# Block-causal attention: the mask of each diagonal block moves from a VectorE write into the fifth score product

## The edit

The 64 zero rows of KR2 are filled with NEG times an indicator of the first chunk of each query block, shifted by one chunk of keys. The fifth product's stationary operand becomes QX, of which 64 rows are a copy of the head's rotary rows and the other 64 are the indicator itself, so that the product adds NEG (now -2^126) where the corner is. QX has four tiles used in turn; GpSimd fills the mask rows once, and a DMA of 64 rows x 512 elements per head, issued by SyncE, copies the rotary rows. TensorE waits for that copy ahead of a head's first score product. VectorE's write and drain are gone.

```diff
+        QX = [place(f"QX{i}", [P, S], FR, a)[0] for i, a in enumerate((bbr_at, bbr_at + 2048, at, diag_at))]
...
+            def rope_copy(h):
+                rows = slice(64 * (h % 2), 64 * (h % 2) + 64)
+                sp.wait_ge(s_mk, 2)
+                sp.wait_ge(s_rh, h // 2 + 2)
+                if h >= 4:
+                    sp.wait_ge(s_sc, 4 * (h - 4) + 4)
+                sp.dma_start(QX[h % 4][rows, :].bitcast(F32), QRS[rows, h, :].bitcast(F32)).then_inc(s_qx[h % 4], 16)
+
+            ROPE_COPY_AT = {FIRST["wo"]: (0, 1), FIRST["wo"] + 1: (2, 3, 4, 5), FIRST["wo"] + 2: (6, 7)}
+
             for b in range(4, FIRST["win"] + 4):
                 load(b)
                 if b == FIRST["uq"]:
                     tables()
                 if b in SWAP_AT:
                     swap(SWAP_AT[b])
+                for h in ROPE_COPY_AT.get(b, ()):
+                    rope_copy(h)
...
-            v.memset(KR2[0][64:128, :].bitcast(F32), 0.0)
-            v.memset(KR2[1][0:64, :].bitcast(F32), 0.0)
...
                 dve.wait_ge(s_sc, n + 1)
-                v.memset(bank[2 + n % 3][0:CHUNK, N - CHUNK:N], NEG)
-                v.drain()
                 v.tensor_reduce(MX[:, n:n + 1], bank[2 + n % 3][:, :N], AX.X, ALU.max, negate=True).then_inc(s_mx, 1)
...
+            pool.wait_ge(s_fc, 16)
+            pool.wait_ge(s_bc, NORMS.index("q") + 1)
+            for i in range(2):
+                rows = slice(64 - 64 * i, 128 - 64 * i)
+                g.memset(KR2[i][rows, 0:CHUNK].bitcast(F32), 0.0)
+                g.tensor_scalar(KR2[i][rows, CHUNK:], FIRST_CHUNKS[rows, 0:S - CHUNK], NEG, None, ALU.mult)
+                for t in (QX[i], QX[i + 2]):
+                    m = g.tensor_copy(t[rows, :], FIRST_CHUNKS[rows, :])
+                m.then_inc(s_mk, 1)
+                g.drain()
...
                 if qb == 0:
+                    pe.wait_ge(s_qx[h % 4], 16 * (h // 4 + 1))
                     pe.wait_ge(s_read["kq"], HEADS + h + 1)
                     pe.wait_ge(s_qr, h // 2 + 2)
...
                 mm(out, QRS[:, h, qs], KR1[:, :N], start=False, stop=False)
-                mm(out, QRS[:, h, qs], KR2[h % 2][:, :N], start=False, stop=True).then_inc(s_sc, 1)
+                mm(out, QX[h % 4][:, qs], KR2[h % 2][:, :N], start=False, stop=True).then_inc(s_sc, 1)
```

More of the change, by code:

```diff
@@ L51 @@
 PI_IN = 3.1415925
-NEG = -3.0e38
+NEG = -2.0 ** 126
 ALU = mybir.AluOpType
@@ L214, in build @@
         SQ = [keep(f"SQ{i}", [P, S]) for i in range(2)]
+        diag_at = base[0]
         DIAG = keep("DIAG", [P, TT, P])
@@ L249, in build @@
         PR_[TT - 1], attn_end = place("P3", [P, S], F32, at)
+        FIRST_CHUNKS, _ = place("FIRST_CHUNKS", [P, S], F32, attn_end - 2048)
         PT = [None, None]
@@ L288, in build @@
         CIN, at = place("CIN", [P, NQ, C], F32, at)
+        bbr_at = at
         BBR, at = place("BBR", [P, NQ, C], F32, at)
@@ L349, in build @@
         s_rq, s_rh, s_qr = sem("rope_turned"), sem("rope_hi"), sem("rope_halves")
+        s_fc, s_mk, s_qx = sem("first_chunks_loaded"), sem("mask_rows"), [sem(f"QX{i}_copied") for i in range(4)]
         s_den, s_b, s_bb, s_neg = sem("ssm_den"), sem("B_loaded"), sem("B_made"), sem("C_negated")
@@ L434, in _ @@
                 sp.dma_start(t[:], d[n]).then_inc(s_spar, 16)
+            sp.dma_start(FIRST_CHUNKS[:], d["first_chunks"]).then_inc(s_fc, 16)
             def spill(j):
@@ L2089 @@
     put("ident", np.eye(P, dtype=np.float32))
+    first = np.zeros((2, 64, TT, 2, CHUNK), np.float32)
+    for b in range(TT):
+        first[:, b, b, 0] = 1.0
+    put("first_chunks", first.reshape(P, S))
     cw = np.concatenate([a["ffn_conv_w"], a["ffn_conv_b"][:, None, :]], axis=1)
```

## The computation

```python
def block(args):
    qn, qr, i = args
    s = (jnp.einsum('bqhd,bkhd->bhqk', qn, k_nope)
         + jnp.einsum('bqhr,bkr->bhqk', qr, k_rope)).astype(jnp.float32) * scale
    q_chunk = (i * Q_BLOCK + jnp.arange(Q_BLOCK)) // CHUNK
    mask = key_chunk[None, :] <= q_chunk[:, None]
    s = jnp.where(mask[None, None], s, -jnp.inf)
    p = jax.nn.softmax(s, axis=-1).astype(v.dtype)
    return jnp.einsum('bhqk,bkhd->bqhd', p, v)
```

## Where the time went without the edit

| | before |
|---|---|
| time, median of three runs (lowest to highest) | 1116.41 us (1116.13 to 1116.67) |
| profiled execution: span, first to last instruction | 1114.4 us (its own time is not listed) |
| TensorE busy | 1102.0 us (99%) |
| VectorE busy | 787.2 us (71%) |
| ScalarE busy | 481.7 us (43%) |
| GpSimd busy | 57.2 us (5%) |
| mean granted TensorE clock | 0.998 |

### One profiled run, no edit

One profiled execution on the slowest core, in us unless ns is written; L12 is line 12 of the kernel. 1 busy time (PEld: TensorE's weight loads), 2 busy tenths in 40 slices (PEclk: granted clock), 3 DMA queues, 4 the chain that ended last, 5 costly groups with the idle time before them and its releaser, 6 DMA issues.

```text
span 1114.4 us, 14976 instructions
## 1 busy us (share of the span) xinstructions
PE 1102.0 (99%) x5712; PEld 912.4 (82%) x5712; DVE 787.2 (71%) x1201; ACT 481.7 (43%) x738; POOL 57.2 (5%) x154
## 2 busy tenths in 40 slices
PE   9999999999999999999999999999999999999997
PEld 6787778888888888888888888888888888888886
DVE  6868948688787788978868876447774477635674
ACT  6556744445324543344452344344442244413443
POOL 1371022000000000000000000000000000000000
PEclk9999999999999999999999999999999999999999
DMA  6331114233343333433378842222223222222222
GB/s 222 109 111 54 39 30 159 76 103 133 104 126 123 113 114 114 133 114 119 99 246 235 257 124 95 95 95 95 96 94 110 98 95 95 92 98 95 92 84 89
DMA packets 65510, 127.38 MB, mean 114 GB/s; under 512 B 22304, under 2 KB 34336, under 8 KB 65440
## 3 DMA queue, kind: packets, MB, share of 16 engines
q1 hardware_dynamic: 64144, 122.12, 34.7%
q0 software_dynamic: 1152, 4.19, 1.0%
q10 hardware_dynamic: 144, 0.13, 0.0%
HBM read 110.23 MB, written 14.88 MB: 112 GB/s over the span
## 4 chain that ended last, share of the span: by engine, by line
PE 92%; DVE 5%; DVEq 1%; issue 1%; DMA 0%; ACT 0%; ACTq 0%
PE bank L1654 28%; PE bank L1656 28%; PE bank L1655 28%; PE bank L2004 1%; PE bank L1993 1%; DVE MX L1165 1%; DVEq L1164 1%; DVE P L1173 1%; PE bank L1980 1%; PE bank L1918 1%; PE bank L1724 1%; PE bank L1910 0%; PE bank L1854 0%; PE bank L1944 0%; PE bank L1946 0%
## 5 line engine op out<-in xcount | busy, mean ns | idle before, releaser
L559 ACT ACTIVATE WH<-RAW 128x1024 fp32r<-128x1024 f32 (+1 forms) x178 | 183.7, 1033 | 368.3 <-PE bank L1656 346.2
L1654 PE MATMUL bank<-GH,WH 128*128 128x512 f32 x816 | 320.5, 393 | 0.0
L1656 PE MATMUL bank<-GH,WL 128*128 128x512 f32 x816 | 317.7, 389 | 0.0
L1655 PE MATMUL bank<-GL,WH 128*128 128x512 f32 x816 | 317.6, 389 | 0.0
L949 DVE TENSOR_TENSOR WL<-RAW,WH 128x1024 fp32r<-128x1024 f32 (+1 forms) x178 | 211.6, 1189 | 39.8 <-ACT WH L559 39.2
L1654 PE MATMUL bank<-AH,WH 128*128 128x512 f32 x570 | 223.4, 392 | 0.5 <-DVE RAWR L1127 0.5
L1656 PE MATMUL bank<-AH,WL 128*128 128x512 f32 x570 | 222.0, 389 | 0.0
L1655 PE MATMUL bank<-AL,WH 128*128 128x512 f32 x570 | 221.8, 389 | 0.0
L1654 PEld LDWEIGHTS bank<-GH,WH 128*128 128x128 f32 x816 | 153.2, 188 | 32.4 <-issue 0.7
L1655 PEld LDWEIGHTS bank<-GL,WH 128*128 128x128 f32 x816 | 153.2, 188 | 32.1 <-issue 0.7
L1656 PEld LDWEIGHTS bank<-GH,WL 128*128 128x128 f32 x816 | 153.1, 188 | 32.0
(11 more groups left out here) (290 smaller groups left out, 1001.2 us busy)
## 6 DMA issues: line engine op xcount, KB each, us to landing
RAW<-in_w_up SPq DMA_DIRECT2D x88, 512.0 KB, 3.7
RAW<-in_w_dn SPq DMA_DIRECT2D x32, 512.0 KB, 3.6
RAW<-in_w_glu SPq DMA_DIRECT2D x16, 512.0 KB, 3.7
RAW<-in_w_dn SPq DMA_DIRECT2D x16, 384.0 KB, 3.0
RAW<-in_w_wo SPq DMA_DIRECT2D x8, 512.0 KB, 3.7
od_scratch<-OO SPq DMA_DIRECT2D x8, 512.0 KB, 3.3
kd_scratch<-KT SPq DMA_DIRECT2D x8, 512.0 KB, 5.1
O<-od_scratch POOLq DMA_DIRECT2D x8, 512.0 KB, 6.0
```

Source lines behind the costliest of these rows:

```text
L559: act_(w_hi(b)[:, :n], RAW[b % RW][:, :n], ACT.Copy).then_inc(s_hi, 1)
L1654: mm(out, wh, hi_[:, k, :], start=start, stop=False)
L1655: mm(out, wh, lo_[:, k, :], start=False, stop=False)
L1656: return mm(out, wl, hi_[:, k, :], start=False, stop=stop)
```

## Expected

VectorE was taken to set the pace in attention, with TensorE close behind and full elsewhere; -4 us of shown gain and +4.6 us of TensorE standing gave about +0.5 us, 1116.8 us, range 1113.5 to 1120.0 us.

## On the chip

About level: a run takes 0.22% more time than it did.

The changed kernel takes 1118.68 us (median of 11 runs, 1117.77 to 1120.82) against 1116.50 us before (11 runs, 1116.12 to 1117.21): a ratio of 1.0022, 95% interval 1.0015 to 1.0030, slower by about 2.2 us. The profiled execution took 1119.87 us, 1.2 us above the median, so terms read from its trace are somewhat larger than those of the medians.

A forecast was written before the change was run, and what follows sets the result against it.

The forecast's parts named there:

- two thirds: In attention, 32 blocks without write and drain free 5.8 us of VectorE's chain; some 4 us of it shows.
- TensorE has little slack: In attention, TensorE is busy 14.07 of 15 us, 14.61 in the last 15 us, so not all freed time shows.
- The first head's copy: At the start of attention, SyncE issues it after 87.74, it lands about 90.3, and TensorE stands about 4.6 us.
- Sum: -4 + 4.6: Whole kernel: shown gain plus TensorE's standing time, about +0.5 us, no difference to speak of, 1116.8 us.
- within 0.2%: Whole kernel: time within 0.2% of before, chance 0.44, against 0.26 for faster and 0.30 for slower.
- The way to a slower end: In attention, TensorE takes nearly all the pace, 1.5 us shows, copy lands 1 us later: 1120.5 us; slower by over 0.2%: 0.30.
- Later copies are early enough: In attention behind the first head, heads come some 7 us apart, so their copies should be early enough.
- GpSimd's rows are in time: GpSimd's mask rows are written about 20 us ahead of use.
- the fifth product costs what it did: In attention, the product that now adds the mask costs no more than before.

## Looking back

### Why the prediction came close, and the term that it lacked

The main cause: the copied rotary rows of the first head come too late, TensorE stands still for 4.56 us at the start of attention, its granted clock falls to 0.50, and the next 6 us of products run at half speed. Together that costs 6.4 us (1118.68 - 1112.30, the time without the write, the stall and the half clock), more than the 4.2 us that VectorE's saved write gives back, so the kernel is 2.2 us slower (1118.68 against 1116.50 us).

- *Removing the write and its drain frees 5.8 us of VectorE's chain, of which two thirds, some 4 us, show.* Right in size. Without write and drain, and with no mask at all, the kernel before took 1112.30 us, 4.2 us less; with both put back into the changed kernel it took 1123.03 us, 4.35 us more than the changed one. The reason given, that TensorE has little slack, holds too: in the first of these TensorE is busy for all of the 60 us from 85 to 145 us and VectorE for 50.66 us. But the two thirds were a guess that no row gave, and so partly luck: the trace of the kernel before shows TensorE idle for only 60 - 57.44 = 2.56 us of this time, less than the 4.2 us that came back. Ends of matmuls are modelled there, so some of its waits do not show.

- *The first head's copy is issued at 87.74 behind a swap, lands at about 90.3, and TensorE stands about 4.6 us.* Right almost to the digit: issued at 88.03, the first score product at 90.36, a stall of 4.56 us. With the copies of the first two heads issued ahead of that swap and nothing else changed, the kernel took 1113.63 us, 0.9973 of before (0.9963 to 0.9982): the same idea is then a gain.

- *Sum: -4 + 4.6, about +0.5 us, 1116.8 us.* Here a term is missing. (The two terms as written add up to +0.6, or 1117.0 us; that is small beside the missing term.) The sum took the stall as time lost once. In the changed kernel's trace the products behind it started 0.43 us apart instead of 0.23 us until about 96.4 us, at a granted clock of 0.50. With 20 unused products that keep TensorE at work while it waits, and the copy as late as before, the clock stayed at 1.00 and the kernel took 1116.60 us: 2.1 us less than the changed kernel, and level with the one before (1.0001, 0.9992 to 1.0009). By the medians the terms are now -4.2 for the write, +4.3 for the stall and whatever else the change adds (1116.60 - 1112.30) and +2.1 for the half clock (1118.68 - 1116.60), +2.2 in all. Some 0.3 us of the last term can be an earlier start, 90.05 instead of 90.36 us. In the traces, from the first score product to the first product behind attention, the changed kernel takes 59.92 us and the one with the filled stall 57.00 us, which gives 2.9 us for the clock; the changed kernel's profiled execution took 1119.87 us, above the median, and why the changed kernel's runs scatter over 3 us was not tried.

- *The time would be within 0.2% as the likeliest case.* It came out just past that line, at 0.22%, inside the range. That is owed to the width of the range, 1113.5 to 1120.0 us, and not to the mechanism: a term of 2.1 us was left out. *The way to a slower end is that only 1.5 us of the freed time shows and the copy lands a microsecond later.* (Its 1120.5 us lies outside the prediction's own range.) Neither happened; the slower end came by the clock, which the prediction did not name.

- *Later copies are early enough, GpSimd's rows are in time, and the fifth product costs what it did.* Right as far as the traces go: behind the first head no wait of TensorE for a copy is shown, GpSimd's last mask row is written by 69.9 us, and with the copies first the time from the first score product to the end of attention is 56.97 us, against 56.83 us in the kernel that has neither copies nor mask rows.

The Trainium skill could have led to the half clock as a rival. Its page "TensorE: Matmul & The Clock Gate", section "What's actually happening", says that the slow state is the default and that activity lifts it; the section "HAM oscillation — how this bites in real kernels" describes waits for a DMA that let the clock fall again. The trace agrees: 0.50 behind 4.56 us without work, 1.00 when the same time is filled. The Trainium skill's spacing of cold products of 512 columns, 426.7 ns ("TensorE: Matmul & The Clock Gate", section "Wait — 56ns, not 53.3ns?"), is what this trace shows (0.43 us); for warm ones the Trainium skill gives 215.7 ns there, and the products here are slower at 0.23 us.

### What to carry to other kernels

A wait that is new on TensorE can cost twice: the time that it stands, and the products behind it at half clock. Here a stall of 4.56 us cost 4.3 and 2.1 us by the medians, and one of 0.70 us left the clock at 1.00; lengths between were not measured. Before moving work off an engine onto a DMA, follow the queue that issues it: a 128 KB copy that itself takes 2.2 us was issued at 88.03 instead of 84.55 us because it stood behind a swap of four issues in SyncE's program order, and issuing it ahead of that swap turned a loss of 2.2 us into a gain of 2.9 us. And when an engine that paces is relieved, ask for the next one: of the 5.8 us that VectorE was freed of, 4.2 showed, and TensorE was then busy for the whole stage.

### What the runs showed of the hardware

- A granted clock that had been at 1.00 fell to 0.50 in a stall of 4.56 us and was back at 1.00 under 7 us after work began again (90.36 us; 1.00 by 97 us); after a stall of 0.70 us, with the copies issued first, it stayed at 1.00.
- Filling that stall with 20 products whose results nobody reads made the kernel 2.1 us faster.
- A copy of 128 KB within SBUF landed 2.3 us after its issue and one of 64 KB 2.5 us (medians): the larger one took no longer. The four issues of one swap held SyncE's queue for 2.41 us.
